# Regrouping TensorE's small attention steps between the k tiles of weight panels in a decoder layer

### Which function is being tuned?

```python
# differential attention, prompt: 8 heads, 4 blocks of 128 queries
s = einsum('bqhcd,bkhcd->bchqk', q, k) * (DA_DK ** -0.5) + bias
s = where(dist >= 0, s, NEG_INF)
p = softmax(s, axis=-1)
a = p[:, 0] - lam * p[:, 1]
o = einsum('bhqk,bkhd->bqhd', a, v)
o = _rmsnorm(o, subln_g) * (1.0 - lam_init)
# cross-attention into 256 memory tokens: 4 heads of 256
s = einsum('bqhd,bkhd->bhqk', q, k) * (MX_DH ** -0.5)
o = einsum('bhqk,bkhd->bqhd', softmax(s, axis=-1), v)
# around them
merged = (gates[:, :, 0] * (o_da @ w_branch[:DA_V_W]) + gates[:, :, 1] * (o_sg @ ...)
          + gates[:, :, 2] * (o_mx @ ...))
x = x + merged @ w_out
```

### What was edited?

In the prompt attention, the turns of the probabilities leave the odd steps: at every even step `q = 2n` TensorE now makes the scores of tile `n + 1`, the values of tile `n - 3` and then the turns of tile `n - 2`. Before, the values of tile `n - 2` stood there, and the turns of that tile one step earlier, by themselves. The turned output of a head moves from step 8h + 16 to the odd step 8h + 17, where it stands alone. In the memory attention of the prompt both score halves of a head stand at slot 1 (before: slots 0 and 2) and both value halves at slot 12 (before: slots 12 and 13). The turned output of the last sample of the memory attention moves ahead of the first scores.

```diff
@@ p_turn_probs
-                wait(pe, p_oout, len([h for h in range(HEADS) if 8 * h + 16 < 2 * n + 3]))
+                wait(pe, p_oout, len([h for h in range(HEADS) if 8 * h + 17 < 2 * n + 4]))
@@ p_step
-                n = (q - 3) // 2
-                if q % 2 == 0 and 0 < q // 2 < TILES_P - 1:
-                    p_score(q // 2 + 1)
-                if q % 2 and 0 <= n < TILES_P:
-                    p_turn_probs(n)
-                if q % 2 == 0 and 4 <= q <= 2 * TILES_P + 2:
-                    p_values(q // 2 - 2)
-                if q % 8 == 0 and 0 <= q // 8 - 2 < HEADS:
+                n = q // 2
+                if q % 2 == 0:
+                    if 0 < n < TILES_P - 1:
+                        p_score(n + 1)
+                    if 0 <= n - 3 < TILES_P:
+                        p_values(n - 3)
+                    if 0 <= n - 2 < TILES_P:
+                        p_turn_probs(n - 2)
+                elif q % 8 == 1 and 0 <= q // 8 - 2 < HEADS:
                     p_turn_out(q // 8 - 2)
@@ prompt_step
-                if slot == 0:
+                if slot == 0 and h == 0:
+                    m_values(NB - 1)
+                elif slot == 1:
                     if h == 0:
-                        m_values(NB - 1)
                         pe.wait_ge(kv_loaded, 32)
                         pe.wait_ge(m_exp, NB)
+                        pe.wait_ge(m_o, NB)
+                        m_turn_o(NB - 1)
                     c_score(h, 0)
-                elif slot == 2:
-                    if h == 0:
-                        pe.wait_ge(m_o, NB)
                     c_score(h, 1)
-                    if h == 0:
-                        m_turn_o(NB - 1)
                 elif slot == 9:
                     if h == 0:
                         pe.wait_ge(m_oout, NB)
                     c_turn_p(h)
-                elif slot in (12, 13):
-                    c_values(h, slot - 12)
+                elif slot == 12:
+                    c_values(h, 0)
+                    c_values(h, 1)
```

### What did one profiled run look like?

How to read it: one execution, slowest core, us unless ns; L and a number is a source line. 1 busy time by engine, 2 the same in 40 slices (tenths; PEclk the granted TensorE clock), 3 DMA queues, 4 the chain that set the end, 5 groups by cost and what they waited for, 6 DMA issues and landing times.

```text
span 1341.3 us, 25811 instructions
## 1 busy us (share of the span) xinstructions
PE 1315.5 (98%) x10082; PEld 1245.4 (93%) x10082; DVE 667.9 (50%) x1167; ACT 524.5 (39%) x1010; POOL 89.9 (7%) x129
## 2 busy tenths in 40 slices
PE   8899999999999999999999999998999999999997
PEld 8889999999888888888988889998999999999997
DVE  6643232223566532222344323567888888863333
ACT  5432321223477632222422343245555555552220
POOL 3620000000001010000000000001000000000001
PEclk9999999999999999999999999998999999999998
DMA  6544222524222197776589111432222222222221
GB/s 240 165 154 163 81 87 76 197 102 150 71 75 71 53 304 226 260 247 207 195 321 342 61 48 48 148 106 72 93 94 94 94 94 94 94 79 90 84 94 71
DMA packets 82087, 179.10 MB, mean 134 GB/s; under 512 B 5869, under 2 KB 40941, under 8 KB 80982
## 3 DMA queue, kind: packets, MB, share of 16 engines
q1 hardware_dynamic: 77750, 158.31, 34.7%
q10 hardware_dynamic: 2496, 12.58, 2.6%
q0 software_dynamic: 1760, 7.08, 1.5%
HBM read 166.13 MB, written 14.18 MB: 134 GB/s over the span
## 4 chain that ended last, share of the span: by engine, by line
PE 62%; issue 31%; DVE 2%; POOL 2%; ACT 1%; DMA 1%; POOLq 0%; SPq 0%; DVEq 0%; ACTq 0%
PE acc L1895 49%; PE ps L2107 2%; PE ps L2088 2%; PE ps L2164 1%; PE ps L2141 1%; PE ps L2272 1%; POOL ssum L1765 1%; PE ps L2288 1%; PE ps L2098 1%; PE ps L2239 1%; PE ps L1922 1%; PE ps L2053 1%; PE ps L2221 1%; DVE w_lo L1183 0%; DMA m_x<-memT 0%
## 5 line engine op out<-in xcount | busy, mean ns | idle before, releaser
L1183 DVE TENSOR_TENSOR w_lo<-w_raw,w_hi 128x1024 fp32r<-128x1024 f32 x144 | 178.0, 1236 | 369.7 <-ACT w_hi L696 368.8
L1895 PE MATMUL acc<-h_hi,w_hi 128*128 128x288 f32 x1152 | 263.2, 310 | 2.5 <-POOL h_lo L1745 2.4
L1895 PE MATMUL acc<-h_lo,w_hi 128*128 128x288 f32 x1152 | 247.5, 296 | 0.0
L1895 PE MATMUL acc<-h_hi,w_lo 128*128 128x288 f32 x1152 | 247.3, 296 | 0.0
L696 ACT ACTIVATE w_hi<-w_raw 128x1024 fp32r<-128x1024 f32 x144 | 152.0, 1056 | 156.4 <-PE acc L2376 74.6
L1895 PEld LDWEIGHTS acc<-h_hi,w_hi 128*128 128x128 f32 x1152 | 183.2, 189 | 13.8 <-issue 9.1
L1895 PEld LDWEIGHTS acc<-h_hi,w_lo 128*128 128x128 f32 x1152 | 184.7, 188 | 0.0
L1895 PEld LDWEIGHTS acc<-h_lo,w_hi 128*128 128x128 f32 x1152 | 184.7, 188 | 0.0
L2349 PE MATMUL acc<-xs_hi,w_hi 128*128 128x288 f32 x352 | 105.2, 299 | 3.5 <-DVE x_sb L1595 3.5
L2349 PE MATMUL acc<-xs_lo,w_hi 128*128 128x288 f32 x352 | 105.5, 300 | 0.0
L2349 PE MATMUL acc<-xs_hi,w_lo 128*128 128x288 f32 x352 | 105.4, 299 | 0.0
(11 more groups left out here) (330 smaller groups left out, 2410.6 us busy)
## 6 DMA issues: line engine op xcount, KB each, us to landing
w_raw<-w_stream SPq DMA_DIRECT2D x166, 512.0 KB, 3.5
v_pg<-cache_v SPq DMA_DIRECT2D x32, 512.0 KB, 5.5
w_raw_b<-w_stream SPq DMA_DIRECT2D x22, 512.0 KB, 4.2
k_even<-cache_k SPq DMA_DIRECT2D x16, 512.0 KB, 6.6
k_odd<-cache_k SPq DMA_DIRECT2D x16, 512.0 KB, 6.7
km_pg<-mem_k ACTq DMA_DIRECT2D x6, 1024.0 KB, 7.2
vm_pg<-mem_v ACTq DMA_DIRECT2D x6, 1024.0 KB, 7.3
x_sb<-xT SPq DMA_DIRECT2D x8, 576.0 KB, 6.0
```

The source lines that it names most:

```text
L1183: nc.vector.tensor_tensor(w_lo[:, u, :], w_raw[:, u, :], w_hi[:, u, :].bitcast(F32), ALU.subtract)\
L1895: last = nc.tensor.matmul(acc[a][:, c, 0:n], w[:, u, k * P:(k + 1) * P], x[:, k0 + k, c * n:(c + 1) * n], start=start and k == 0 and t == ...
```

### How long did it take before?

| | |
|---|---|
| time, median of 3 runs | 1344.37 us (1343.51 to 1346.86) |
| profiled execution: time, span | 1343.05 us, 1341.3 us |
| granted TensorE clock | 0.992 of full speed |
| TensorE matmul busy | 1315.5 us, 98% |
| TensorE weight load busy | 1245.4 us, 93% |
| VectorE busy | 667.9 us, 50% |
| ScalarE busy | 524.5 us, 39% |
| GpSimd busy | 89.9 us, 7% |
| DMA | 179.10 MB, mean 134 GB/s |

### What was predicted before the run?

TensorE, busy nearly all the time, was taken to bound the kernel. 1344.4 us plus 16 us of waits plus 2 us for late squares minus 3 us saved gave about 1359 us, range 1347 to 1367.

### Faster or slower?

The edit cost 2.6% of the run time.

The changed kernel takes 1381.24 us (median of 4 runs, 1374.05 to 1384.82) against 1344.29 us before: 1.0264 times the time, interval 1.0237 to 1.0291. It is slower by 37 us. The forecast of 1359 us had the direction, and under half of the size.

What follows compares the result with a forecast made beforehand.

Steps and rivals of the forecast that it cites:

- the price of the waits: Prompt attention: seven w_lo meetings between logits at 2.3 us each, 16 us, plus 2 us for late squares.
- a saving there: Memory attention: eight separate score and value groups join a neighbour, each saving about 0.17 us of weight-load idling, about 1.4 us.
- The chain and its place: Prompt attention: later turns shift ScalarE's copy and split, w_lo and logits by 2.3 us; the next score waits, seven times.
- The second effect: Prompt attention: after each stall the previous head's squares come later than the exponentials want; 2 us added.
- The 0.2 us a head saved at the four turns behind the turned output: Prompt attention: fourth-tile turns no longer follow the turned output by one k tile; 0.2 us a head, 1.6 us together.
- The rival: VectorE and ScalarE, found idle, absorb the shift; only savings remain: 1341 us, not slower; chances faster 0.07, within 0.3% 0.09.

### Why was the prediction right in direction and under half of the size?

The main cause of the 37 us is in-order work on VectorE and ScalarE. A head's four last turns moved from an odd step to behind the scores and values of the next even step. ScalarE copies these turns before it evacuates a gate panel and rounds the next weights, VectorE makes w_lo from the rounded weights before it does the next logits, and the score of the widest tile needs the banks that these logits free. TensorE, which had met that score with no time to spare and with no wait beyond 0.16 us of its weight load, idled 2.5 us before it in seven heads. With only VectorE's w_lo put behind those logits, and TensorE's order left as changed, the kernel took 1352.9 us in place of 1381.2 us: the waits of 2.5 us and the lower clock behind them went together.

The step that failed is the price of the waits. The forecast found the right chain, but counted each wait of TensorE at its own length and nothing more, guessed a second, shorter wait of each head at 2 us in all, saw no wait in the memory attention and booked a saving there instead. Time and forecast are 22 us apart. About 10 us of this is the lower clock behind the waits (8.0 us in the prompt's stage, 1.7 us in the memory stage), about 8 us are waits of the prompt's attention that were put too low, and about 4 us are the memory attention, where 1.4 us were booked as saved and 2.5 us were lost.

Point by point:

- The chain and its place: right. The wait was said to be 7 x 2.3 = 16 us; it measured 7 x 2.5, 17.6 us.
- The second effect, the squares of the previous head in the way of the exponentials: right in kind, too small. It was put at 2 us as a guess, without following its chain. The copy, four squares, exponentials, combination, norm and logits add up to a chain of 5.8 us, longer than TensorE's two steps, and cost 0.2 to 1.4 us in each of six heads, 5.0 us in all (7.4 us where the clock stayed full). With the squares and the norm moved behind the exponentials and logits that TensorE waits for, the prompt's stage fell from 141.4 us (with w_lo alone put later) to 137.2 us.
- The clock: left out. This is the largest missing term. The sum took each wait at its own length and let TensorE go on at full speed behind it. In the changed kernel the granted clock fell to 0.50 behind five of the seven waits of 2.5 us. With the same waits filled by products that nothing uses, the prompt's stage was 8.0 us shorter, at full clock throughout, and the kernel took 1371.8 us in place of 1381.2 us. The spread fits it: the four runs of the changed kernel went from 1374.05 us at a mean granted clock of 0.990 to 1384.82 us at 0.978, while the filled one's lay within 1.2 us.
- The memory attention: the wrong sign. Here the failed step took the 0.17 us that the weight load idled before a score of the prompt for the price of an interruption. With two score groups and two value groups joined, a head took 20.56 us in place of 20.55 us: nothing was saved; before the memory attention's scores of a later head the weight load had not idled at all. What the same edit did cost was overlooked, although it stands in the diff: the turned output of the last sample now comes ahead of all scores, so TensorE waits for VectorE's o_m once, 2.3 us, which the two score halves had covered before. With this half of the change alone the kernel took 1346.7 us against 1345.2 us, and its memory stage was 2.5 us longer. In the profiled execution of the whole change the lower clock added 1.7 us there.
- The 0.2 us a head saved at the four turns behind the turned output: right. Before, the weight load idled 0.28 us ahead of these turns in seven heads, after the change it doesn't. A head without its waits comes to 13.94 us in place of 14.16 us.

As a sum: the prompt's stage grew by 32.2 us, of which 24.2 us are waits less what was saved (measured with the waits of 2.5 us filled and the clock full) and 8.0 us the lower clock; the memory stage grew by 4.2 us, 2.5 us with the wait alone and 1.7 us by the clock. Together 36.4 us of the 37 us.

The rival, that the two side engines would absorb the shift because they are mostly idle, fell: ScalarE is busy 38% and VectorE 49% of the span, and both wait in the middle of the chain for the next link: VectorE idled 2.28 us for w_hi before it could make w_lo.

What stays open: why the clock fell behind five of the seven equal waits and not behind the first two. With VectorE's and ScalarE's orders both changed a wait of 0.53 us was left at the score of 128 columns in six heads. It was not taken away, so it isn't shown what the prompt's regrouping gives without any wait; from the head's length less that wait it would be a gain of 1.5 us over seven heads, an estimate.

### What carries over to other kernels?

When a small step of the busiest engine moves, follow what the other engines do in program order between that step's result and the next thing that the busiest engine needs from them. A delay goes through every instruction between, including those for quite another purpose. It comes out where the busiest engine so far met its input with no time to spare. If the result has waits of a few microseconds in it, add a term for the clock behind them. And do not price an interruption by the idle time of the weight load: compare the length of a whole period with and without it.

### What did the runs show of the hardware?

- Behind a wait of about 2.5 us of an otherwise busy TensorE the granted clock went from 1.00 to 0.50, but not each time: behind five of seven in one execution. The single wait of 1.8 to 2.3 us in the memory stage brought it in two of the five profiled kernels that have it (2.3 and 2.1 us there). Ten products of a constant 128x128 tile with itself (2.5 us), put where TensorE would have waited, kept the clock at 1.00.
- Waits of 0.5 to 1.3 us, thirteen of them in a stage of 141.4 us, left it at 1.00; so did six of 1.2 to 1.4 us in the kernel with the filler.
- Interrupting the panels less often saved no time in the memory attention: with two groups of small products fewer, a head took 20.56 us against 20.55 us.
